# Extra matmuls on constants ahead of TensorE's waits in a four-layer SSD, attention and MoE trunk

**Profiler page.** How to read it: one execution, slowest core, us unless ns; L and a number is a source line. 1 busy time by engine, 2 the same in 40 slices (tenths; PEclk the granted TensorE clock), 3 DMA queues, 4 the chain that set the end, 5 groups by cost and what they waited for, 6 DMA issues and landing times.

```text
span 1585.4 us, 18135 instructions
## 1 busy us (share of the span) xinstructions
PE 1398.3 (88%) x7008; PEld 928.9 (59%) x7008; DVE 646.6 (41%) x1353; ACT 488.2 (31%) x878; POOL 82.4 (5%) x110
## 2 busy tenths in 40 slices
PE   6998989799968886999598886999799988879996
PEld 6998557544347455443397454544499954655442
DVE  3885557510044445100341436100379556662002
ACT  3554234211134332211242332211255433322111
POOL 1000520000010000000000000000000034000000
PEclk9999689699978566999799567999799978978998
DMA  7445004589922016799372127699334420174990
GB/s 279 160 166 180 1 1 139 233 346 393 374 74 87 0 50 269 296 395 387 82 209 94 37 66 291 264 382 395 117 134 169 166 74 1 54 317 191 393 372 26
DMA packets 48329, 303.75 MB, mean 192 GB/s; under 512 B 6851, under 2 KB 10115, under 8 KB 13171
## 3 DMA queue, kind: packets, MB, share of 16 engines
q1 hardware_dynamic: 44848, 291.00, 47.7%
q0 software_dynamic: 3104, 11.14, 2.6%
q10 hardware_dynamic: 290, 0.44, 0.1%
HBM read 299.94 MB, written 2.62 MB: 191 GB/s over the span
## 4 chain that ended last, share of the span: by engine, by line
PE 75%; DVE 10%; issue 9%; ACT 4%; POOL 1%; DMA 1%; DVEq 0%; POOLq 0%; ACTq 0%
PE ps L406 14%; PE ps L655 14%; PE ps L422 8%; PE ps L683 7%; PE ps L693 7%; PE ps L638 5%; PE ps L548 2%; PE ps L499 2%; PE ps L584 2%; PE ps L604 2%; PE ps L567 2%; DVE tile_lo L1030 1%; PE ps L566 1%; DVE x L1075 1%; PE ps L486 1%
## 5 line engine op out<-in xcount | busy, mean ns | idle before, releaser
L406 PE MATMUL ps<-xt_parts,tile_hi 128*128 128x256 f32 x1696 | 314.1, 286 | 17.6 <-DVE tile_lo L1030 17.3
L406 PEld LDWEIGHTS ps<-xt_parts,tile_hi 128*128 128x128 f32 x1696 | 269.5, 194 | 20.0 <-issue 14.8
L1030 DVE TENSOR_TENSOR tile_lo<-ring,tile_hi 128x1024 fp32r<-128x1024 f32 x154 | 188.2, 1224 | 170.8 <-ACT tile_hi L784 169.6
L406 PE MATMUL ps<-xt_parts,tile_lo 128*128 128x256 f32 x848 | 241.8, 285 | 0.0
L784 ACT ACTIVATE tile_hi<-ring 128x1024 fp32r<-128x1024 f32 x154 | 163.1, 1063 | 240.8 <-PE ps L406 165.9
L655 PE MATMUL ps<-ring,xg 128*64 128x512 f32 x1024 | 225.4, 592 | 0.0
L406 PEld LDWEIGHTS ps<-xt_parts,tile_lo 128*128 128x128 f32 x848 | 164.7, 194 | 0.0
L655 PEld LDWEIGHTS ps<-ring,xg 128*64 128x64 f32 x1024 | 73.3, 137 | 143.9 <-issue 143.8
L422 PE MATMUL ps<-tile_hi,lhs_parts 128*128 128x512 f32 x384 | 129.5, 415 | 16.8 <-issue 11.3
L1366 DVE COPY ybuf<-ps 128x512 f32<-128x512 f32 x32 | 22.1, 692 | 248.9 <-PE ps L683 248.9
L683 PE MATMUL ps<-ring,hT 128*64 128x512 f32 x512 | 116.9, 598 | 3.8 <-ACT hT L975 3.8
(11 more groups left out here) (223 smaller groups left out, 1724.1 us busy)
## 6 DMA issues: line engine op xcount, KB each, us to landing
ring<-in_moe_w SPq DMA_DIRECT2D x192, 1024.0 KB, 8.6
ring<-in_ssd_w_in SPq DMA_DIRECT2D x40, 1024.0 KB, 5.0
ring<-in_ssd_w_out SPq DMA_DIRECT2D x16, 1024.0 KB, 4.9
ring<-in_ca_w_in SPq DMA_DIRECT2D x12, 1024.0 KB, 9.5
ring<-in_swa_w_in SPq DMA_DIRECT2D x6, 1024.0 KB, 10.6
ring<-in_swa_w_out SPq DMA_DIRECT2D x4, 1024.0 KB, 4.8
ring<-in_ca_w_out SPq DMA_DIRECT2D x4, 1024.0 KB, 4.9
ln_gb<-in_ln_mix_g POOLq DMA_DIRECT2D x4, 512.0 KB, 4.3
```

The costliest lines, as they stand in the source:

```text
L406: t = pe.matmul(ps[pg % 4][:, c * T:c * T + T], w[:, c, k * P:k * P + P], xt_parts[:, part, k, :], start=k == 0 and m == 0, stop=k == KT - ...
L1030: dve.tensor_tensor(lo, w, hi.bitcast(F32), ALU.subtract).then_inc(S["tile_lo"], 1)
```

**Old kernel.**

- time, median of 3: 1582.52 us (1575.83 to 1587.22)
- profiled execution: 1587.22 us, span 1585.4 us
- mean granted TensorE clock: 0.868 of full speed
- TensorE matmul busy: 1398.3 us (88%), 7008 instructions
- VectorE, ScalarE busy: 646.6 us (41%), 488.2 us (31%)
- DMA: 303.75 MB, mean 192 GB/s
- chain that ended last: PE 75%, DVE 10%, issue 9%, ACT 4%

**Reference program.**

```python
for i in range(DEPTH):                       # DEPTH = 4
    kind = i % N_MIXERS                      # 0 SSD, 1 sliding window, 2 chunked attention
    mix = (ssd_mixer, swa_mixer, chunk_attn_mixer)[kind](x, ...)
    x = layer_norm(ALPHA * x + mix, ln_mix_g[i], ln_mix_b[i])
    ffn = moe_ffn(x, router_w, router_bias, moe_w_gate[i], moe_w_up[i], moe_w_down[i])
    x = layer_norm(ALPHA * x + ffn, ln_ffn_g[i], ln_ffn_b[i])

def moe_ffn(...):                            # t: 256 x 1024
    scores = sigmoid(t @ router_w); sel = scores + router_bias
    # best of 4 groups by the sum of its top two, then the top 2 experts in it
    # gates: the two scores, normalised to 1
    for e in range(16):
        y += gates[:, e:e+1] * ((silu(t @ w_gate[e]) * (t @ w_up[e])) @ w_down[e])
```

**Modification.** A helper keep_busy issues n matmuls of two constants (a 128 x 128 identity and a 128 x 128 matrix of ones, both fp32r) into columns 384 to 511 of a PSUM bank, which nothing reads before it is written anew. It is called ahead of both waits of each norm's turn of x (100 and 24), in the scan from head 3 on (6), in each head of attention ahead of the wait for the probabilities and of the wait for their transpose (10 each), ahead of the router's wait for x (16) and ahead of the wait for the window count (30). Waits that guard the PSUM bank are moved or repeated ahead of it.

```diff
--- before.py
+++ after.py
@@ -379,9 +379,16 @@
             def unit(u, r):
                 return ring[:, slot(u), :].rearrange("p (a b) -> p a b", a=r)
 
+            def keep_busy(bank, n):
+
+                for _ in range(n):
+                    pe.matmul(ps[bank][:, SC:512], ident_r[:, :], ones_r[:, :], start=True, stop=True)
+
             def turn_x(n):
 
                 for tt in range(TT):
+                    if n > 0:
+                        keep_busy(3 if n % 2 == 0 else 0, (100, 24)[tt])
                     if n == 0:
                         pe.wait_ge(S["x_in"], 16)
                         pe.wait_ge(S["consts"], 7)
@@ -482,7 +489,7 @@
                         pe.wait_ge(S["proj_free"], pg0 + 20)
                     if h >= 3:
                         pe.wait_ge(S["seg_sb"], 2 * (j * NH + h - 2))
-
+                        keep_busy(h % 3, 6)
                     pe.matmul(ps[h % 3][:, 0:SC], pick[:, h:h + 1].to_broadcast([2 * NH, P]), acT[:, :],
                               start=True, stop=True).then_inc(S["bc_ps"], 1)
 
@@ -568,9 +575,10 @@
 
                 def turn_p(h):
                     b = 2 + h % 2
-                    pe.wait_ge(S["p_sb"], AH * m + h + 1)
                     if h >= 2:
                         pe.wait_ge(S["pt_sb"], AH * m + h - 1)
+                    keep_busy(b, 10)
+                    pe.wait_ge(S["p_sb"], AH * m + h + 1)
                     pe.transpose(ps[b][:, 0:P], lg[:, h % 2, 0:P], ident[:])
                     pe.transpose(ps[b][:, P:2 * P], lg[:, h % 2, P:2 * P], ident[:])
                     pe.transpose(ps[b][:, 2 * P:SC], lg[:, h % 2, 2 * P:SC], ident[:]).then_inc(S["pt_ps"], 1)
@@ -578,6 +586,9 @@
                 def pv(h):
                     lo, kvh, kc = heads(h)
                     b = 4 + (h // 4) % 4
+                    if h >= 1:
+                        pe.wait_ge(S["pt_sb"], AH * m + h)
+                    keep_busy(2 + (h + 1) % 2, 10)
                     pe.wait_ge(S["pt_sb"], AH * m + h + 1)
                     c = T * ((h % 4) // 2)
                     o = ps[b][lo:lo + DH, :]
@@ -596,6 +607,9 @@
                 project_out(L, 8, lambda ct: None)
 
             def moe(L, g):
+                if L == 0:
+                    pe.wait_ge(S["zeroed"], 6)
+                keep_busy(7, 16)
                 xt_wait(2 * L + 1)
                 if L == 0:
                     pe.wait_ge(S["rt_in"], 16 * 3)
@@ -621,6 +635,7 @@
                 pe.matmul(ps[0][:, 2 * NE:3 * NE], ones_r[:, :], chosen[:, 1, :], start=False, stop=True)\
                     .then_inc(S["pos_ps"], 1)
 
+                keep_busy(1, 30)
                 pe.wait_ge(S["nwin_sb"], L + 1)
                 g1 = pe.snap(g + pe.value_load(nwin[0:1, 0:1], min_val=1, max_val=T // CAP))
                 pe.wait_ge(S["xlo_sb"], L + 1)
```

**Forecast.** The prediction took the kernel as bound by TensorE nearly everywhere, at half clock in parts. Plus 10 us for norms and routing and plus 35 us for attention and scan made net plus 45 us: 1628 us, 8 in 10 between 1535 and 1770.

**Effect.** Slower: a run takes 11.7% more time than it did.

The changed kernel takes 1756.91 us (median of 4 runs, 1754.06 to 1762.04) against 1584.05 us before: a ratio of 1.1165, 95% interval 1.1105 to 1.1225, or 173 us slower. The profiled execution has a span of 1752.3 us against 1585.4 us.

What follows compares the result with a forecast made beforehand.

Steps and rivals of the forecast that it cites:

- the clock in attention and scan: Attention and scan: fillers raise the half clock only in part, costing plus 35 us in the two together.
- raised in part only: Clock in attention and scan: expected to rise partly, since steady TensorE work had not lifted it in attention; plus 35 us.
- some 110 us in both layers: Attention, if the clock stays at half: 4.3 us a head on top, less the stalls.
- up to 70 us: Scan, if the clock stays at half: loss from the six fillers a head, repaid only at full clock.
- the 22.8 us of stalls in the forecast: Attention: waits in which fillers can vanish, part of about 100 us of fillers hidden in waits.
- 4.1 us for a head at full clock: Attention: 1.94 us of work plus 20 fillers at 0.11 us, against 3.88 us at half clock; nothing gained.
- The strongest case for a gain: Full-width fillers lift attention and scan at once, stalls swallow most, projections and gathers start fast: near 1540 us; over 1% faster: 0.33.
- The price of one extra matmul: All fillers: 0.11 us each at full clock, set by the weight load; about 224 us in all, 435 us at half.
- Norms and routing: Plus 10 us together: plus 4 to 5 us at each of three norms ahead of a mixer, about zero at four routings.
- The waits were absorbed as forecast: About 100 us of fillers vanish in waits: 66.5 us ahead of the transposes, 22.8 us in attention, some 10 us elsewhere.

**Why the prediction was right in its direction and wrong in its size.**

**The main cause, with its number.** The kernel became 173 us slower because TensorE was already at work through most of attention and for long parts of the scan, at half clock, and the extra matmuls (128 columns, fp32r) did not lift that clock: each took 0.22 to 0.23 us, and only about 10 us of them in each attention fell into waits. With the attention's extra matmuls taken out again and everything else kept, the kernel took 1636.84 us instead of 1756.91 us: 120 us (122 us in the traces, between the same instructions; 110 us if each time is taken against the kernel before on its own chip). With the scan's taken out as well it took 1588.12 us: another 49 us. What is left, with extra matmuls at the norms and in the routing alone, was 13.6 us slower than the kernel before on the same chip.

**The step that failed: the clock in attention and scan.** The forecast (1628 us) took the clock there as "raised in part only" and put 35 us on the two together. (1757 us still lies in its range of 1535 to 1770 us, because the range was wide enough to hold the case of a clock that stays at half.) The clock was not raised at all in attention (0.51 after, 0.52 before), and in the scan only at the first sums of squares. The term measures 122 us in attention and 46 us in the scans by the traces, 168 us in place of 35 us. The forecast had worked out the right price for this case, "some 110 us in both layers" of attention at half clock and "up to 70 us" in the scan, and then weighed it down with a hope that no row of the profile carried. The rows said the opposite. In attention before the change TensorE was busy from end to end of four heads, and still had 0.50; then it waited 2.72 us (the 22.8 us of stalls in the forecast):

```profile
525.00:530.00 5.00, 5.00 (x14) 2.69 (x14) 2.78 (x12) 2.00 (x8) 0.00 (x0) 0.50 0.00 0
530.00:535.00 5.00, 5.00 (x16) 2.84 (x15) 3.26 (x13) 1.55 (x6) 0.00 (x0) 0.50 0.00 0
...
541.24 0.47 PE L574 MATMUL ps<-ident,arena 128*128 128x128 f32 x1 [2.72 <-DVE arena L1259]
```

The trace of the changed kernel shows the scan's turn:

```profile
188.93 0.69 PE L493 MATMUL ps<-acT,pick 64*128 64x384 f32 x1
...
192.49 0.69 PE L493 MATMUL ps<-acT,pick 64*128 64x384 f32 x1
...
198.14 3.20 PE L517 MATMUL ps<-arena,ones 128*128 128x256 f32 x8
...
205.83 0.43 PE L493 MATMUL ps<-acT,pick 64*128 64x384 f32 x1
...
207.81 0.44 PE L493 MATMUL ps<-acT,pick 64*128 64x384 f32 x1
```

A head of the scan takes 3.56 us (188.93 to 192.49) at half clock, and 1.98 us (205.83 to 207.81) at full clock, behind the sums of squares (L517, eight instructions on 256 columns of fp32). The broadcast matmul goes from 0.69 us to 0.43 us. Without extra matmuls a head took 2.09 us at half clock (171.52 to 173.61 us in the trace before) and 1.16 us at full clock (189.38 to 190.54 us), so six narrow ones at full clock cost nearly all that the full clock gives. In the kernel before, the scan had 0.50 from 160 to 180 us, 0.69 in the next 10 us, in which its first sums of squares run (from 184.04 us), and 0.83 in the 20 us behind.

**In the scan the narrow ones may have done worse than nothing.** In the four kernels that had them (each with two scans) the scan opened with 44 to 51 us at half clock every time. In the three without them this stretch was 3, 7, 10, 27, 27 and 27 us long: with the waits alone the first scan had 0.78 from 156 to 166 us, well before any sum of squares, where the changed kernel had 0.51, though it fell to half again behind. So part of the 46 us is clock that the scan would at times have got by itself. Why it comes earlier in one scan than in another is not shown.

**Why the clock stayed low.** In each head of attention twenty matmuls of the same type, as many and on the same constants, but 256 columns wide, brought the first attention to a clock of 1.00 and the kernel to 1657.2 us; ten fp32 matmuls of 128 columns, as two instructions each, brought it to 0.95 and the kernel to 1658.44 us. So with the type kept, twice the width was enough; and with the width kept, so was the fp32 type. It was this kind, narrow and fp32r, that failed, and not the number of instructions. What the two kinds that worked have in common is not shown by a run of its own. The Trainium skill, "TensorE: Matmul & The Clock Gate", section "What's actually happening", says that the gate goes by how busy the engine has recently been. In attention before the change the engine worked without a pause for 15.6 us at a time and stayed at 0.50, so a full busy column did not go with a full clock here.

**Full clock would not have paid in attention.** The forecast gave 4.1 us for a head at full clock with twenty fillers, against 3.88 us at half clock without. Measured were 4.59 us with the fp32 kind and 4.74 us with the 256-column kind, so this part was right in its sign and 0.5 to 0.6 us low. The strongest case for a gain, an end near 1540 us, had to have attention and scan lifted and most fillers hidden in waits; with attention lifted by 256-column fillers the kernel still took 1657.2 us, and with the scan lifted in the same way and no fillers in attention 1608.5 us, against 1581.01 us for the kernel before on that chip. Fewer wide ones for each head were not tried, so it stays open whether any number of them pays.

**The price of one extra matmul was right.** The forecast had 0.11 us at full clock and double that at half: a hundred took 11.12 us in the chain, and ten took 2.19 to 2.33 us at half clock. The Trainium skill, "TensorE: Matmul & The Clock Gate", section "LDWEIGHTS (loading the stationary operand)", gives the nanoseconds of a weight load as its columns over 1.2, which makes an estimate of 107 ns for 128 columns. The 0.111 us at full clock is near it; at half clock 0.22 to 0.23 us were measured, double that, and there the measured figure counts.

**Norms and routing were right within 5 us.** The forecast was plus 10 us in all: 4 to 5 us for each norm ahead of a mixer, nothing for those ahead of a routing. The traces give plus 11.8 us for the three norms ahead of a mixer (a hundred extra matmuls took 11.1 us where the wait was 6.15 us) and minus 6.3 us for the four norms with routing, where the router's matmuls took 3.7 to 4.5 us instead of 7.0 us. That is plus 5.5 us together. The kernel with these alone was 13.6 us slower than the kernel before. Set against the trace of the kernel that has only the moved waits, 13.8 us shorter, its norms, routers and first gathers took 4.9 us more, and its scans, which have no extra matmul in either, 7.5 us more. So how much of the 13.6 us norms and routing cost stays open, between some 5 us and all of it.

**The waits were absorbed as forecast.** Idle time ahead of the norm's transposes fell from 66.5 us to 9.6 us (the forecast counted all 66.5 us, but some 10 us of them stand ahead of the very first transposes, where no extra matmul is), ahead of attention's transposes from 22.8 us to 5.7 us. About 90 us of fillers went there with the gathers' and the scan's waits (12.0 us to none, 8.8 to 3.4 us). Hiding them saved nothing by itself. Ahead of the routing a hundred stood in a wait of 8.4 us and took 11.1 us, and the gain there came from the router and the gathers, which then ran at full clock.

**The moved waits had no part.** With them in place and no extra matmul the ratio to the kernel before was 1.0022 (0.9993 to 1.0050).

**What to carry to other kernels.**

Before adding dummy matmuls for the clock, look at whether TensorE waits in the low-clock stretch at all. Where it is busy from end to end, a filler is work on the path, and it must bring back more than its own time: here 20 fillers cost 2.5 us at full clock, and the doubled clock gave back 1.8 us of the head's 3.88 us. A wait can take fillers only up to its length divided by the measured start-to-start time of the filler, which for 128 fp32r columns was 0.111 us at full clock and 0.22 to 0.23 us at half. And before fillers are judged by the time of the kernel, look at the granted clock of the stretch they are meant for: here the kind decided whether it rose at all.

**What the hardware showed that was not expected.**

- A filler of 256 columns raised the clock where one of 128 columns did not, at the same number of instructions: 1.00 against 0.51 in the first attention, and 1.00 against 0.50 in the scan from 166 to 186 us.
- The wide ones cost hardly more once the clock is up: six in a head of the scan took 0.91 us at full clock (165.07 to 165.98 us) and six narrow ones 0.82 us (206.99 to 207.81 us). A head of attention took 4.74 us with 256 columns, 4.59 us with fp32 pairs, where the narrow ones left it at 8.36 us.
- Narrow fillers kept a clock that was already high in some places and not in others. A hundred in a row took 11.12 us in each of the seven norms, behind the experts or the output projection, and the scan had 1.00 from 206 to 236 us after its first sums of squares, where the kernel before had 0.83 from 190 to 210 us. But attention took its first ten at full clock (1.33 us, at 522.39 us) and was at half by 528.59 us (2.39 us for ten), and the scan had 1.00 from 146 to 156 us and 0.51 in the next 10 us. What tells the two apart is not shown.
- A TensorE without a pause is not a TensorE at full clock: 15.6 us of transposes and products in a row, three times over in the first attention, left it at 0.50.
